# Routed expert rows through DRAM tables by indirect DMA, in place of one-hot matmuls, in a two-layer trunk on one core

## The diff under test

Two tables in DRAM are added. All of `slot_rows` but the first 256 of its 2048 rows is cleared early, paced by the weight stream. In the first slab of the first expert, VectorE works out a row number for each of a token's two choices, and four indirect DMAs of 128 rows write the token rows into `slot_rows`. For each expert but the first, GpSimd's queue loads the 128 slot rows into `slot_buf`, and TensorE turns them with eight transposes in place of the gather. The outputs of all experts but the last are stored to `y_rows` unweighed; in the last expert's slabs, four indirect DMAs pick the rows of each token's two choices (a zero row where there is none), and VectorE adds them, weighed, to `xs`. The gather of the first expert and the scatter of the last one stay one-hot matmuls.

```diff
+LOADS = EXPERTS - 1
+SLOT_ROWS = EXPERTS * T
+ZERO_ROW = LOADS * P
+X_PER_PASS = 4 + 4
+PLACE_STEPS = 8
+CLEARS = 2 * LOADS + 1
...
+        slot_buf = sb("slot_buf", [P, D])
+
+        slot_rows = nc.dram_tensor("slot_rows", (SLOT_ROWS, D), F32, kind="Internal").ap()
+        y_rows = nc.dram_tensor("y_rows", (ZERO_ROW + 1, D), F32, kind="Internal").ap()
...
+        y_buf = merged_flat[:, 0:D]
+        picked_buf = [slot_buf[:, :], merged_flat[:, D:2 * D]]
...
-        moe_rows_over = [over(f"moe_rows{b}", [P, D], F32, pair_at + 4 * D * b) for b in range(TB)]
+        moe_rows_over = [over(f"moe_rows{b}", [P, D], F32, pair_at + 4 * D * (2 * b + 1)) for b in range(TB)]
...
+            nc.gpsimd.memset(slot_buf[:, :], 0.0).then_inc(zeros_ready, 1)
+            pool.wait_ge(zeros_ready, 1)
+            for n in range(2 * LOADS):
+                pool.wait_ge(unit_used, mixer_base(1) - 3 * (2 * LOADS - n))
+                pool.dma_start(slot_rows[T + n * P:T + (n + 1) * P, :], slot_buf[:, :]).then_inc(rows_cleared, 16)
+            pool.dma_start(y_rows[ZERO_ROW:ZERO_ROW + 1, :], slot_buf[0:1, :]).then_inc(rows_cleared, 16)
...
+            def rows_at(n):
+                return bass.IndirectOffsetOnAxis(ap=n, axis=0)
+
+            pool.wait_ge(rows_cleared, 16 * CLEARS)
+            pool.wait_ge(rows_ready, 1)
+            for j in range(2 * TB):
+                nc.gpsimd.indirect_dma_start(out=slot_rows, out_offset=rows_at(row_i[:, j:j + 1]),
+                                             in_=moe_rows[j % TB], in_offset=None).then_inc(rows_sent, 16)
+            pool.wait_ge(rows_sent, 16 * 2 * TB)
+            n_pass = pool.value_load(n_pass_i[0:1, 0:1], min_val=1, max_val=2)
+            with pool.Fori(0, n_pass) as r:
+                with pool.Fori(0, LOADS) as e:
+
+                    pool.wait_ge(gathered, 2 * EXPERTS * r + 2 * e + 2)
+                    pool.dma_start(slot_buf[:, :],
+                                   slot_rows[bass.ds(T * e + P * r + T, P), :]).then_inc(slots_loaded, 16)
+
+                    pool.wait_ge(y_weighted, 2 * EXPERTS * r + 2 * e + 2)
+                    pool.dma_start(y_rows[bass.ds(P * e, P), :], y_buf).then_inc(y_stored, 16)
+
+                pool.wait_ge(picks_ready, r + 1)
+                pool.wait_ge(y_stored, 16 * LOADS * r + 16 * LOADS)
+                pool.wait_ge(gathered, 2 * EXPERTS * r + 2 * EXPERTS)
+                for j in range(2 * TB):
+                    if j >= 2:
+                        pool.wait_ge(x_updated, X_PER_PASS * r + (X_BEFORE + j - 1))
+                    pool.sem_inc(pick_asked, 1)
+                    nc.gpsimd.indirect_dma_start(out=picked_buf[j % 2], out_offset=None, in_=y_rows,
+                                                 in_offset=rows_at(pick_i[:, j:j + 1])).then_inc(picked[j % 2], 16)
...
-            def weigh_y(g, used):
+            def keep_y(used, stores, share=1.0):
 
                 act.wait_ge(unit_used, used)
-                act.wait_ge(share_ready, g + 1)
-
-                act.wait_ge(x_updated, X_BEFORE + 4 * g)
+
+                act.wait_ge(y_stored, stores)
                 for q in range(2):
-                    copy(merged_flat[:, q * 512:(q + 1) * 512], bank[3 + q][:, :], stat[:, 60:61]).then_inc(y_weighted, 1)
-
-            def y_hi(g):
+                    copy(y_buf[:, q * 512:(q + 1) * 512], bank[3 + q][:, :], share).then_inc(y_weighted, 1)
+
+            def y_hi(r, g):
 
                 for q in range(2):
                     cols = slice(q * 512, (q + 1) * 512)
                     act.wait_ge(y_weighted, 2 * g + q + 1)
-                    copy(pair_hi[1][:, cols], merged_flat[:, cols]).then_inc(y_hi_ready, 1)
-
-            def step(i, g, y=None, last_turn=False):
+                    copy(pair_hi[1][:, cols], y_buf[:, cols]).then_inc(y_hi_ready, 1)
...
-                        step(i, g + 1, y=g)
+                        step(i, g + 1, stores=16 * LOADS * r + 16 * e)
...
+            def place_rows(r_):
+                done = [0]
+
+                def placed(ins):
+
+                    done[0] += 1
+                    ins.then_inc(place_step, 1)
+                    dve.wait_ge(place_step, PLACE_STEPS * r_ + done[0])
+
+                in_pass = places[:, :, bass.ds(EXPERTS * r_, EXPERTS)]
+                placed(stt(by_expert(r(16)), rank, -float(T), places[:, :, 0:8], ALU.mult, ALU.add))
+                placed(stt(by_expert(r(296)), rank, -float(P), in_pass, ALU.mult, ALU.add))
+                for c in range(2):
+                    chosen = by_expert(r(32 + 16 * c))
+                    tt(by_expert(r(232 + 16 * c)), by_expert(r(16)), chosen, ALU.mult)
+                    tt(by_expert(r(160 + 16 * c)), by_expert(r(296)), chosen, ALU.mult)
+                    last = tt(by_expert(r(264 + 16 * c)), in_pass, chosen, ALU.mult)
+                placed(last)
+                for c in range(2):
+                    nc.vector.tensor_reduce(r(208 + 2 * c, TB), by_expert(r(232 + 16 * c)), AX.X, ALU.add)
+                    nc.vector.tensor_reduce(r(192 + 2 * c, TB), by_expert(r(160 + 16 * c)), AX.X, ALU.add)
+                    last = nc.vector.tensor_reduce(r(212 + 2 * c, TB), by_expert(r(264 + 16 * c)), AX.X, ALU.add)
+                placed(last)
+                ts(row_i[:, :], r(208, 4), float(SLOT_ROWS), None, ALU.add).then_inc(rows_ready, 1)
+
+                ts(r(216, 4), r(212, 4), -0.5, None, ALU.is_ge)
+                ts(r(220, 4), r(212, 4), P - 0.5, None, ALU.is_le)
+                ts(r(224, 4), r(208, 4), -T - 0.5, None, ALU.is_le)
+                placed(ts(r(228, 4), r(192, 4), float(EXPERTS * P - ZERO_ROW), None, ALU.add))
+                placed(tt(r(216, 4), r(216, 4), r(220, 4), ALU.mult))
+                placed(tt(r(216, 4), r(216, 4), r(224, 4), ALU.mult))
+                placed(tt(r(216, 4), r(216, 4), r(228, 4), ALU.mult))
+                ts(pick_i[:, :], r(216, 4), float(ZERO_ROW), None, ALU.add).then_inc(picks_ready, 1)
+
+            def add_picked(r_, j):
+
+                dve.wait_ge(picked[j % 2], 32 * r_ + 16 * (j // 2 + 1))
+                dve.wait_ge(x_updated, X_PER_PASS * r_ + (X_BEFORE + j))
+                rows = xs[:, j % TB, :]
+                stt(rows, picked_buf[j % 2], r(92 + j, 1), rows, ALU.mult, ALU.add).then_inc(x_updated, 1)
...
+                if last_turn:
+                    if i == 7:
+                        choose_slots(last_pass, g)
+                    if i == 9:
+                        turned_onehot(last_pass)
+                    add_picked(last_pass, i - 7)
...
+                    if i == 1:
+                        place_rows(rr)
...
-            def gather(g, first=False):
-
-                pe.wait_ge(onehot_ready, g + 1)
-                if not first:
-
-                    pe.wait_ge(slots_lo_ready, 2 * g)
...
+            def turn_slots(g, loads_done):
+
+                pe.wait_ge(slots_loaded, loads_done)
+                pe.wait_ge(slots_lo_ready, 2 * g)
+                for k in range(DC):
+                    last = nc.tensor.transpose(bank[5 + k // 4][:, (k % 4) * P:(k % 4 + 1) * P],
+                                               slot_buf[:, k * P:(k + 1) * P], ident)
+                    if k % 4 == 3:
+                        last.then_inc(gathered, 1)
...
-                if y is not None and 2 <= i < 6:
-                    scatter(y, i - 2)
-                if i == 6:
-                    turn_onehot(g)
-                if i == 7 and not last_turn:
-                    gather(g + 1)
+                if i == 7 and loads_done is not None:
+                    turn_slots(g + 1, loads_done)
+                if i == 8 and last_pass is not None:
+                    turn_onehot(last_pass, g)
```

More of the change, by code:

```diff
@@ L62 @@
 I32 = mybir.dt.int32
+U32 = mybir.dt.uint32
 ALU = mybir.AluOpType
@@ L142, in trunk @@
         n_pass_i = sb("n_pass_i", [P, 1], I32)
+        row_i = sb("row_i", [P, 2 * TB], U32)
+        pick_i = sb("pick_i", [P, 2 * TB], U32)
+        slot_buf = sb("slot_buf", [P, D])
+        slot_rows = nc.dram_tensor("slot_rows", (SLOT_ROWS, D), F32, kind="Internal").ap()
+        y_rows = nc.dram_tensor("y_rows", (ZERO_ROW + 1, D), F32, kind="Internal").ap()
         bank = [ctx.enter_context(nc.psum_tensor(f"bank{i}", [P, 512], F32)) for i in range(8)]
@@ L244, in trunk @@
         moe_h_lo_ready = sem("moe_h_lo_ready")
+        zeros_ready = sem("zeros_ready")
+        rows_cleared = sem("rows_cleared")
+        rows_ready = sem("rows_ready")
+        rows_sent = sem("rows_sent")
+        slots_loaded = sem("slots_loaded")
+        y_stored = sem("y_stored")
+        picks_ready = sem("picks_ready")
+        pick_asked = sem("pick_asked")
+        picked = [sem(f"picked{i}") for i in range(2)]
         onehot_ready = sem("onehot_ready")
@@ L261, in trunk @@
         dve_step = sem("dve_step")
+        place_step = sem("place_step")
         def raw_slot(s):
@@ L320, in slab_bank, with scatter_bank @@
```

(85 more changed lines are left out.)

## What the kernel has to compute

```python
def moe_swiglu(h, router_w, router_b, w_gate, w_up, w_down):
    logits = (h @ router_w).astype(jnp.float32) + router_b.astype(jnp.float32)
    top_val, top_idx = lax.top_k(logits, TOP_K)              # TOP_K = 2 of N_EXPERTS = 8
    top_w = jax.nn.softmax(top_val, axis=-1)
    combine = jnp.sum(jax.nn.one_hot(top_idx, N_EXPERTS, dtype=jnp.float32) * top_w[..., None], axis=-2)
    y = jnp.zeros_like(h)
    for e in range(N_EXPERTS):
        y = y + combine[..., e:e + 1].astype(h.dtype) * swiglu(h, w_gate[e], w_up[e], w_down[e])
    return y

def reference(x, ...):
    for layer in range(DEPTH):                               # DEPTH = 2
        h = rmsnorm(x, ln_mix_g[layer])
        x = x + hybrid_mixer(h, ...)
        h = rmsnorm(x, ln_ffn_g[layer])
        x = x + (swiglu(h, ...) if layer % 2 == 0 else moe_swiglu(h, ...))
    return rmsnorm(x, ln_final_g)                            # D_MODEL 1024, FFN_HIDDEN 2816
```

## Baseline

| | |
|---|---|
| time, median of 3 | 1584.1 us (1581.2 to 1584.4) |
| span of the profiled execution | 1581.9 us |
| TensorE busy over the span | 1532.3 us (97%) |
| VectorE busy | 1125.0 us (71%) |
| ScalarE busy | 913.9 us (58%) |
| GpSimd busy | 4.8 us |
| DMA over the span | 407.78 MB, mean 258 GB/s |
| granted TensorE clock, mean | 0.984 |
| expert stage, 770 to 1572 us | TensorE 795.73 us busy of 802, DMA 331 GB/s |
| dense and mixer stages, 60 to 700 us | TensorE 629.42 us busy of 640, DMA 172 GB/s |

### Its profile

How to read it: one execution, slowest core, us unless ns; L and a number is a source line. 1 busy time by engine, 2 the same in 40 slices (tenths; PEclk the granted TensorE clock), 3 DMA queues, 4 the chain that set the end, 5 groups by cost and what they waited for, 6 DMA issues and landing times.

```text
span 1581.9 us, 24499 instructions
## 1 busy us (share of the span) xinstructions
PE 1532.3 (97%) x9222; PEld 1369.1 (87%) x9222; DVE 1125.0 (71%) x1005; ACT 913.9 (58%) x881; POOL 4.8 (0%) x11
## 2 busy tenths in 40 slices
PE   6999999899998999999799999999999999999996
PEld 6999999899998999998688888888888888888885
DVE  4566556544545655655697988989889898898985
ACT  5444334533435353343576867768677686776874
POOL 0000000000000000000000000000000000000000
PEclk9999999999999999999699999999999999999998
DMA  7435555455553445554698998989989899998980
GB/s 286 165 137 182 186 185 187 141 188 185 185 186 144 142 161 184 185 185 160 256 367 334 369 359 340 358 334 367 353 345 359 332 369 344 349 363 331 369 312 27
DMA packets 56443, 407.78 MB, mean 258 GB/s; under 512 B 6272, under 2 KB 6272, under 8 KB 7232
## 3 DMA queue, kind: packets, MB, share of 16 engines
q1 hardware_dynamic: 55440, 402.99, 68.6%
q0 software_dynamic: 656, 2.88, 0.5%
q10 hardware_dynamic: 288, 1.05, 0.2%
HBM read 405.84 MB, written 1.05 MB: 257 GB/s over the span
## 4 chain that ended last, share of the span: by engine, by line
PE 96%; DVE 2%; ACT 1%; issue 0%; DMA 0%; DVEq 0%; SPq 0%; ACTq 0%
PE bank L1127 94%; PE bank L1443 1%; PE bank L1158 1%; ACT merged L412 0%; PE bank L1200 0%; DMA xs<-x 0%; ACT merged L391 0%; DVE xs L683 0%; DVE w_lo L308 0%; ACT w_hi L300 0%; DVE stat L683 0%; DVE h_lo L683 0%; DVE route L683 0%; DVE stat L688 0%; ACT gate_buf L391 0%
## 5 line engine op out<-in xcount | busy, mean ns | idle before, releaser
L308 DVE TENSOR_TENSOR w_lo<-raw,w_hi 128x2048 fp32r<-128x2048 f32 (+1 forms) x407 | 873.4, 2160 | 231.0 <-ACT w_hi L300 230.8
L300 ACT ACTIVATE w_hi<-raw 128x2048 fp32r<-128x2048 f32 (+1 forms) x407 | 721.5, 1809 | 0.9 <-DMA raw<-stream 0.2
L1127 PE MATMUL bank<-h_hi,w_hi 128*128 128x256 f32 x1280 | 366.4, 286 | 0.9 <-DVE h_lo L691 0.9
L1127 PE MATMUL bank<-h_lo,w_hi 128*128 128x256 f32 x1280 | 364.3, 285 | 0.0
L1127 PE MATMUL bank<-h_hi,w_lo 128*128 128x256 f32 x1280 | 364.2, 285 | 0.0
L1127 PE MATMUL bank<-w_hi,pair_hi 128*128 128x512 f32 x792 | 318.8, 403 | 0.0
L1127 PE MATMUL bank<-w_hi,pair_lo 128*128 128x512 f32 x792 | 310.7, 392 | 0.0
L1127 PE MATMUL bank<-w_lo,pair_hi 128*128 128x512 f32 x792 | 309.9, 391 | 0.0
L1127 PEld LDWEIGHTS bank<-h_hi,w_hi 128*128 128x128 f32 x1280 | 247.9, 194 | 2.7 <-issue 2.0
L1127 PEld LDWEIGHTS bank<-h_lo,w_hi 128*128 128x128 f32 x1280 | 247.8, 194 | 0.5
L1127 PEld LDWEIGHTS bank<-h_hi,w_lo 128*128 128x128 f32 x1280 | 247.6, 193 | 0.0
(11 more groups left out here) (137 smaller groups left out, 1366.6 us busy)
## 6 DMA issues: line engine op xcount, KB each, us to landing
raw<-stream SPq DMA_DIRECT2D x383, 1024.0 KB, 4.8
weights_small<-layer_weights POOLq DMA_DIRECT2D x2, 768.0 KB, 7.1
xs<-x SPq DMA_DIRECT2D x1, 1024.0 KB, 5.5
weights_small<-gains POOLq DMA_DIRECT2D x2, 512.0 KB, 6.7
out<-merged ACTq DMA_DIRECT2D x2, 512.0 KB, 2.7
vec<-small SPq DMA_DIRECT2D x1, 300.0 KB, 2.9
weights_small<-tables POOLq DMA_DIRECT2D x1, 256.0 KB, 3.8
```

Source lines behind the costliest of these rows:

```text
L300: last = nc.scalar.activation(w_hi[:, start:start + cols.stop - cols.start], raw_of(s)[:, cols], ACT.Copy)
L308: last = nc.vector.tensor_tensor(lo_of(s)[:, cols], raw_of(s)[:, cols], w_hi[:, start:start + cols.stop - cols.start].bitcast(F32), ALU.su ...
L1127: return nc.tensor.matmul(dst, lhs_t, rhs, start=start, stop=stop)
```

## A guess before measuring

TensorE's issue time was taken to bound the expert stage: net 4.4 us an expert, 31 us in all, plus some 2 us for the turned one-hot, against 1 to 5 us of stall, gave 1553.5 us, range 1546 to 1566.

## Measured

The edit saved 2.3% of the run time.

The changed kernel takes 1547.7 us (1547.4 to 1549.7) beside 1583.6 us of the kernel before on the same chip, a ratio of 0.9771 (95% interval 0.9757 to 0.9784): 35.9 us or 2.3% less. Its profiled execution has a span of 1546.2 us, 35.7 less than the one of before.

What follows compares the result with a forecast made beforehand.

Steps and rivals of the forecast that it cites:

- the time is the sum of TensorE's issue intervals: Expert stage: TensorE busy 100.00 of 100 us, so what leaves its list leaves the span, if others keep up.
- turned one-hot: Seven experts: it goes too, a little under half a microsecond each, some 2 us more saved.
- removed gather: Each of seven experts: 32 products leave TensorE's list, 3.52 us.
- removed scatter: Each of seven experts: eight products leave TensorE's list, 1.8 us.
- eight added transposes: Each of seven experts: turning the loaded slots adds 0.11 us a transpose, 0.9 us for eight.
- The stalls: Index arithmetic in the first expert and four row sums in the last: an estimated 1 to 5 us.
- four added row sums: VectorE, last expert: counted with the index arithmetic in an estimated 1 to 5 us of stall.
- DMA as the rival: Expert stream: mean rate stays 352 GB/s, an expert takes 101 us, kernel ends near 1602 us; slower 0.06.
- tens of microseconds to spare: Table trips through DRAM: tens of microseconds between request and use.

Runs made afterwards that it cites:

- the gather side alone: Kernel before, with only the slot rows going through the table, outputs scattered by one-hot matmuls in every expert: 1565.8 us, ratio 0.9879.
- the output side: Changed kernel with the one-hot gather put back in every expert and the slot table left out: 1570.2 us, ratio 0.9913.

## Looking back

### Why the prediction was right, and which terms were off

The main cause of the 35.9 us is TensorE's own issue time. In the expert stage it was busy without a gap before (668.00 of 668 us) and after (the same), and the change took instructions out of its list: an expert went from 98.50 to 93.50 us, 35.0 us for the seven experts that changed.

The claim that the time is the sum of TensorE's issue intervals held. Each side tried by itself paid what its instructions took, within 0.15 us an expert. With only the gather replaced, the kernel took 1565.8 us instead of 1584.2; with only the scatter and the turned one-hot replaced, 1570.2. A gain through less work on VectorE would have come with the second and not with the first, and the first gave the larger part, with VectorE at 90.19 of 100 us.

The removed gather, forecast at 3.52 us an expert, and the removed scatter, at 1.8, were right: they are differences of starts in the trace. The durations of single matmuls there (0.28 us for a gather product, 0.39 for a scatter product) overlap. Multiplied by the counts they would have promised 9.0 and 3.1 us an expert, 2.5 and 1.7 times what these products really took. The eight added transposes were put at 0.9 us, and that was right too: they took 0.79, and the product behind them 0.09 more than usual.

Three small terms of the sum were off. The turned one-hot was put at a little under half a microsecond in each expert and at some 2 us in all. The first was right, 0.36 us and 0.09 more for the product behind it; the total was a slip, as seven times 0.45 is 3.2. The gather also lengthened the product behind it, by 0.06 us, which the forecast left out, 0.4 us for seven. The stalls were put at an estimated 1 to 5 us, some 2.4 in the stated time; they were 1.5, all of it behind the 2.8 us of index arithmetic in the first expert. The four added row sums of the last expert, 1.28 us each on VectorE, cost TensorE nothing: they found room in the gaps that VectorE had there. Together these are some 2.5 us. The forecast was 30.6 us less. The experts' 35.0 less the stall of 1.5 are 33.5, and from the first to the last of TensorE's gate transposes, one pair in each slab, the two traces differ by 33.1 us.

The other half of what the forecast fell short by lies outside the stage, and the forecast had no part in it. 1.9 us were there already when the first gather began (771.7 against 769.8 us), and already 130 us into the span, before the first new instruction, a clearing at 160 us, had run. Over the six kernels profiled that moment lies between 768.9 and 773.2 us in no order that follows their code, so those 1.9 us are a difference between executions and no gain of the change. 0.6 us lies behind the last slab. In the medians, too, what lies outside the stage varies by this much: with 2.1 MB of further table writes in each of seven experts an expert took the same 93.5 us, and the median was 1550.7 us, 3.0 more. So some 2 us of the 35.9 are probably owed to the executions and not to the change, whose own part is the 33 us of the stage. The measured 1547.7 us is 1.7 above the lower end of the forecast range of 1546 to 1566, and the sum was too cautious by 2.5 us where it can be compared.

DMA as the rival was rightly priced. The forecast set 380 GB/s of demand against the 428 GB/s that the same queue moved while the ring of stream buffers refilled; the stage then ran at 385. With 2.1 MB of further writes in each of seven experts it ran at 407 GB/s with TensorE busy throughout; with 6.3 MB it stuck at 424, ScalarE waited for the stream 150 times (136.1 us), and the kernel took 1584.3 us. So the change uses up nearly half of the room there was (352 to 385 of 424 GB/s). The Trainium skill, in DMA: Bandwidth & Descriptors, section Where 436 GB/s comes from, says that for transfers between HBM and SBUF the HBM side binds at about 358 GB/s. By that rule an estimate for the changed kernel would be 35.6 MB at 358 GB/s, 99 us an expert and no gain; the measurement decides, 385 GB/s and 424 on this one busy core. The Trainium skill, in HBM Reference, section Specifications (TRN2), states about 425 GB/s for a core that streams alone, and the 358 as the share of each core where both cores of a pair stream. The 424 here, on a core whose neighbour ran nothing of this program, agrees with the first; no run here shows the second.

What stays open: the gather side alone shortened an expert by 2.55 us, where its instructions account for 2.70 and where the full change, less the output side, gives 2.71. The 0.15 us an expert shows as no wait in the trace. It is spread over the expert: a slab with no gather, scatter or one-hot in it takes 8.43 us there, from the first product behind one gate's transposes to that behind the next, and 8.42 in the kernel before and in the changed one. Its cause is not known.

### What to carry to other kernels

Where an engine is busy without a gap, price its instructions by the distance between their starts, not by their durations, and include what they add to the product behind them; here just that came back. Moving permutation work from a saturated TensorE to DMA paid here because the bytes fitted. To judge that beforehand, take the demand after the change (bytes of a stage over its new, shorter time) and set it against the highest rate that the same trace shows in a refill, as the mean rate under a full ring tells the demand and not the limit. In these runs the landing time of the stream was the early sign of the limit (4.9 us at 383 GB/s, 7.5 at 406, 23.4 at 424); the DMA share was none, since it read 0.98 with room to spare.

### What the runs showed of the hardware that was not expected

The DMA share tells little near its end. It was 0.94 at 352 GB/s, 0.98 at 385, 1.01 at 407 with no harm, and 1.01 at 424 with the kernel stuck on it.

TensorE stayed at half its rate for longer at the start of some executions, and the granted clock in the record doesn't show it. Windows of 18 to 20 us (time; busy us and instructions of TensorE, its weight loads, VectorE, ScalarE and GpSimd; granted clock, DMA share, GB/s), in the kernel before, the kernel after, and the kernel with 6.3 MB of further table writes in each of seven experts:

```profile
18.00:20.00 2.00, 2.00 (x11) 2.00 (x11) 2.00 (x4) 2.00 (x3) 0.00 (x0) 1.00 0.98 410
```

```profile
18.00:20.00 2.00, 2.00 (x18) 2.00 (x17) 2.00 (x4) 2.00 (x3) 0.00 (x0) 1.00 0.98 410
```

```profile
18.00:20.00 2.00, 2.00 (x10) 2.00 (x11) 2.00 (x6) 2.00 (x2) 0.00 (x0) 1.00 1.01 422
```

All three show a clock of 1.00, with 11, 18 and 10 matmuls of the same code begun in 2 us: starts 0.21 us apart in the first and third, 0.12 in the second. In the kernel before this lasted until 21.2 us, and its first 41 weight products began within 7.02 us, where the kernel after took 5.02 (16.36 to 23.38, and 16.48 to 21.50). This accounts for all of the 1.9 us above. It looks like a matter of the execution and not of the code, as the second and the third kernel have the same work up to there, with one profiled execution of each. The Trainium skill, in TensorE: Matmul & The Clock Gate, section What's actually happening, says that the number of matmuls that run slowly at the start differs from run to run of the same kernel; these traces agree.

At the other end, the eight products of the last scatter, after the same 2.75 us of waiting for VectorE, started 0.43 us apart before (the first two 0.59) and 0.22 to 0.34 after; here the record does show the level, 0.50 (1.2 GHz) against 1.00 (2.4 GHz). Counted from the last slab, VectorE's last addition ended 1.1 us earlier by it and the kernel only 0.6: the final norm waits for a table load of ScalarE (1.28 us), which starts before the additions are done and came 0.6 us earlier.

An indirect DMA of 128 rows of 4 KB held GpSimd for 1.0 to 2.3 us, and the plain one of the same size for 0.53; the indirect writes landed 6.7 to 12.1 us after their issue. The load that reads the written rows was issued 14.1 us after the last write (817.98 against 803.91 us), and the last picked rows were added 15.3 us after their issue, so the forecast's tens of microseconds to spare were some 15 there; TensorE shows no wait for either.
